# A PEER layer on one Trainium2 core: when the gathered pieces of v are added

## The chip, the cores and the metric

The kernel runs on one core of a Trainium2 chip. The metric is the device time of one execution in microseconds (us). It was measured in three runs, and their median counts.

## The reference, cut to what matters

The program computes two transformer blocks over 256 tokens of width 2048. Only the end of the second block matters here, a product-key expert layer (PEER). For each token the layer has picked 128 of 16384 experts (8 heads, 16 picks each) and gives each pick a weight:

```python
u = jnp.take(peer_u, i_blk, axis=0)
a = jax.nn.gelu(jnp.einsum("td,thkd->thk", x_blk, u)) * g_blk
v = jnp.take(peer_v, i_blk, axis=0)
return jnp.einsum("thk,thkd->td", a, v)
```

The result is added to x, and the sum is normalised (rmsnorm) and scaled by `g_final`. All data are 32-bit floats. `peer_v` has 16384 rows of 2048 elements, and the 256 tokens form two halves of 128.

## The kernel before, in words

The last stage is `peer_stage` (from L2208). It first computes the weights: GpSimd gathers a row of `peer_u` for each of the 256 (half, pick) pairs, and VectorE takes its dot product with h2 (`dot`, L2370). The sum over v is then computed in two ways, one for each half of v's columns:

- **Columns 0 to 1023, by TensorE.** The weights are laid out as a dense matrix `by_expert` (two halves, 128 rows of keys, 128 tokens). All of `peer_v`'s left columns are then streamed through as 128 slabs of 512 KB, and each slab is multiplied by its part of `by_expert` for both halves (`slab`, matmul on L2469). There are six slab buffers (`SLOTS`), and SyncE loads slab m once slab m - 6 has been used (L2288).
- **Columns 1024 to 2047, by VectorE.** GpSimd gathers, for each of the 256 (half, pick) pairs, one 1024-element piece per token (L2311, 512 KB in all). VectorE multiplies a piece by its weight per token and adds it to `summed`, shown in the profile as `x_and_pieces` (`add_piece`, L2409). There are eight piece buffers (`GR`): the gather of piece n waits until piece n - 8 has been added (`piece_used`). The first gather waits for the last dot product.

**Laying out the weights.** For every token one matmul of a one-hot column matrix and a weighted one-hot row matrix writes a 128x128 matrix into PSUM (`spread`, L2462). The one-hot tiles have eight slots, used as a low and a high group of four. The first half's weights are laid out earlier. For the second half there are 16 rounds of 8 tokens, and three engines share each round:

- ScalarE copies the low group's result out of PSUM (`read_out`, L2536), makes the next round's low group of columns (four Abs on L2520, one Relu on L2525), and then copies the high group's result.
- VectorE makes the low group of rows (`rows_by_vector`, L2342), the high group of columns (`cols_by_vector`, L2347) and the high group of rows (L2342). Each of these calls waits on `hot_used`, the count of spreads done, until its slots are free. Behind them it adds one piece, piece r in round r.
- TensorE does the eight spreads, low group first. It waits for the rows (`rows_hot`), the columns (`cols_hot`) and, before each group, for the PSUM bank to have been read (`read`).

The order on each engine is written out by hand. TensorE starts the slabs once all of `by_expert` has been read out. Behind the rounds VectorE adds pieces 16 to 255. When both are done it adds TensorE's result to x (`left`, L2427), ScalarE squares both parts (L2605, L2611), and the normalised result is written.

The right half of x comes back from DRAM into `summed` (issued on L2285), and the first add waits for it (`sums_in`). The left half of x and `g_final` are loaded when SyncE is at slab 64.

Of the kernel before, what the change touches and what calls it, by code (L numbers as in the profile page):

```python
# [26 lines left out]
P = 128  # L27
T = 256
NH = T // P
# [16 lines left out]
PICKS = PH * TOPK  # L46
# [2161 lines left out]
def peer_stage(core, block, p, peer_u, peer_v, counts, gain, out):  # L2208
# [19 lines left out]
    with ExitStack() as local:  # L2228
# [88 lines left out]
        def _(dve):  # L2317
# [21 lines left out]
            def rows_by_vector(at):  # L2339
                dve.wait_ge(hot_used, P + at + 4)  # L2340
                for n in range(at, at + 4):
                    nc.vector.tensor_scalar(row_hot[:, n % 8, :], iota, turned_keys[:, 0, n:n + 1],  # L2342
                                            turned_w[:, n:n + 1], ALU.is_equal, ALU.mult).then_inc(rows_hot, 1)

            def cols_by_vector(at):
                dve.wait_ge(hot_used, P + at + 4)
                nc.vector.tensor_tensor(col_hot[:, at % 8:at % 8 + 4, :], iota.unsqueeze(1).broadcast_to([P, 4, NKEYS]),  # L2347
                                        turned_keys[:, 1, at:at + 4].unsqueeze(2).broadcast_to([P, 4, NKEYS]),
                                        ALU.is_equal).then_inc(cols_hot[at % 8 // 4], 4)
# [32 lines left out]
            for u in range(UNITS):  # L2382
                for j in range(TOPK):
                    n = u * TOPK + j
# [19 lines left out]
            def add_piece(n):  # L2404
                dve.wait_ge(piece_landed[n % GR], n // GR * 16 + 16)
                if n >= NH:
                    dve.wait_ge(piece_used, n - NH + 1)
                half, c = n % NH, n % NH * PICKS + n // NH
                nc.vector.scalar_tensor_tensor(out=summed[:, half, :], in0=pieces[:, n % GR, :], scalar=weight[:, c:c + 1],  # L2409
                                               in1=summed[:, half, :], op0=ALU.mult, op1=ALU.add).then_inc(piece_used, 1)  # L2410

            for r in range(P // 8):
                rows_by_vector(8 * r)
                cols_by_vector(8 * r + 4)
                rows_by_vector(8 * r + 4)
                if r == 0:
                    dve.wait_ge(sums_in, 16)
                add_piece(r)
            for n in range(P // 8, NH * PICKS):
                add_piece(n)  # L2420

            dve.wait_ge(x_back, 16)
# [366 lines left out]
```

## Time and profile before

| what | value |
|---|---|
| median of 3 runs | 3127.6 us (3127.3 to 3127.68) |
| the profiled execution: its own time | 3130.38 us |
| its span | 3128.6 us |
| mean granted TensorE clock of the span | 0.901 |
| busy in the span: TensorE / VectorE / ScalarE / GpSimd | 2540.4 / 2132.0 / 1162.6 / 802.1 us |
| the 16 rounds of the second half's weights | 2576.6 to 2637.6 us |
| the slab matmuls | 2638.9 to 3078.6 us |
| the 256 adds of pieces | 2579.7 to 3114.2 us |

Times within the execution are counted from the start of the span. The median is 2.8 us under the profiled execution's own time. A sum of differences, read from the profile, is applied to the median. "Busy" adds up the instructions of an engine; an engine can be idle with nothing lost where another sets the time.

### The profile page before, as it was taken

The page shows a single profiled execution, that of the slowest core. Times are in us where ns is not written, and L with a number is a line of the kernel's source. Part 1 is how long each engine was busy: PE and PEld are TensorE (multiplying, and loading weights), DVE is VectorE, ACT ScalarE, POOL GpSimd, SP SyncE. Part 2 cuts the span into 40 slices and gives each one's busy share as a digit, 9 for nine tenths or more (in the row PEclk, how much of TensorE's full clock was granted, in tenths as well). Part 3 has the DMA queues.
Part 4 walks back from the last instruction along what each step waited for, and adds up shares of the span by engine and source line. Part 5 has one row for each costly group of instructions (what it writes and reads, how often), then busy time and mean ns, then how long its engine had stood idle before and what let it go on. Part 6 is the DMA issues. An engine that isn't in the chain of part 4 may idle for free. (4 is left out here: it accounts for less than half of the span.)

```text
span 3128.6 us, 32055 instructions
## 1 busy us (share of the span) xinstructions
PE 2540.4 (81%) x11369; PEld 1972.4 (63%) x11369; DVE 2132.0 (68%) x2958; ACT 1162.6 (37%) x1968; POOL 802.1 (26%) x563
## 2 busy tenths in 40 slices
PE   7998999999999999999999996454234006999993
PEld 6777878888888878888777896444233005444441
DVE  4997455455454565645446569999999988665668
ACT  4356454343434455535554442111299005000000
POOL 0000000010100000000000004666678865444445
PEclk9999999999999999999999998777555559999997
DMA  9543555556556546546335568999999996999998
GB/s 251 180 134 121 183 173 189 189 189 198 185 191 188 188 149 231 188 147 209 119 117 185 197 214 306 408 401 401 389 372 420 420 389 198 409 409 406 409 409 334
DMA packets 294495, 813.39 MB, mean 260 GB/s; under 512 B 33113, under 2 KB 73281, under 8 KB 260320
## 3 DMA queue, kind: packets, MB, share of 16 engines
q1 hardware_dynamic: 220400, 408.87, 38.9%
q0 software_dynamic: 73728, 402.69, 32.3%
q8 instruction: 75, 1.23, 0.2%
q14 instruction: 52, 0.43, 0.0%
q10 hardware_dynamic: 240, 0.18, 0.0%
HBM read 807.48 MB, written 4.19 MB: 259 GB/s over the span
## 5 line engine op out<-in xcount | busy, mean ns | idle before, releaser
L199 DVE TENSOR_TENSOR wl<-ring,wh 128x1024 fp32r<-128x1024 f32 (+2 forms) x616 | 731.6, 1229 | 641.5 <-ACT wh L194 638.9
L194 ACT CAST wh<-ring 128x1024 fp32r<-128x1024 f32 (+2 forms) x616 | 609.5, 1039 | 648.4 <-PE ps L215 587.3
L213 PE MATMUL ps<-wh,th 128*128 128x512 f32 (+1 forms) x1600 | 630.7, 394 | 10.8 <-DVE wl L199 6.0
L1965 POOL DMA_INDIRECT expert_rows<-in_peer_u,index x256 | 483.7, 1890 | 599.5 <-DVE wl L199 426.9
L215 PE MATMUL ps<-wh,tl 128*128 128x512 f32 (+1 forms) x1600 | 621.6, 388 | 0.0
L214 PE MATMUL ps<-wl,th 128*128 128x512 f32 (+1 forms) x1600 | 621.5, 388 | 0.0
L2370 DVE CUSTOM_DVE_ANT_0 junk<-expert_rows,h 128x2048 f32<-128x2048 f32 x236 | 532.3, 2289 | 22.9 <-DMA expert_rows<-in_peer_u,index 21.2
L2409 DVE SCALAR_TENSOR_TENSOR x_and_pieces<-expert_pieces,const,x_and_pieces 128x1024 f32<-128x1024 f32 x256 | 327.6, 1284 | 168.4 <-DMA expert_pieces<-in_peer_v,piece_index 79.5
L2469 PE MATMUL ps<-expert_slabs,by_expert 128*128 128x512 f32 x1024 | 439.7, 592 | 0.7 <-ACT by_expert L2536 0.7
L213 PEld LDWEIGHTS ps<-wh,th 128*128 128x128 f32 x1600 | 302.0, 189 | 77.1 <-issue 8.0
L2469 PEld LDWEIGHTS ps<-expert_slabs,by_expert 128*128 128x128 f32 x1024 | 194.5, 190 | 245.3 <-issue 244.4
L215 PEld LDWEIGHTS ps<-wh,tl 128*128 128x128 f32 x1600 | 301.4, 188 | 62.5
L214 PEld LDWEIGHTS ps<-wl,th 128*128 128x128 f32 x1600 | 301.7, 189 | 59.8
L709 POOL TENSOR_TENSOR square<-relu 128x512 f32<-128x512 f32 x32 | 48.4, 1534 | 662.6 <-ACT relu L664 662.6
L2462 PE MATMUL ps<-col_hot,row_hot 128*128 128x128 f32 x512 | 103.1, 371 | 127.1 <-ACT row_hot L2531 102.0
L213 PE MATMUL ps<-wh,fh 128*128 128x512 f32 x512 | 199.5, 390 | 0.0
L215 PE MATMUL ps<-wh,fl 128*128 128x512 f32 x512 | 199.2, 389 | 0.0
L214 PE MATMUL ps<-wl,fh 128*128 128x512 f32 x512 | 199.2, 389 | 0.0
L2478 PE MATMUL ps<-const,expert_rows 128*128 128x128 f32 x320 | 70.7, 412 | 153.4 <-DMA expert_rows<-in_peer_u,index 152.5
L2462 PEld LDWEIGHTS ps<-col_hot,row_hot 128*128 128x128 f32 x512 | 90.7, 268 | 139.7 <-ACT col_hot L2525 57.7
L2605 ACT ACTIVATE result<-x_and_pieces 128x1024 f32<-128x1024 f32 x2 | 2.1, 1057 | 472.8 <-DVE x_and_pieces L2409 472.7
L2311 POOL DMA_INDIRECT expert_pieces<-in_peer_v,piece_index x128 | 132.9, 1038 | 138.6 <-DVE x_and_pieces L2409 127.5
(347 smaller groups left out, 2978.7 us busy)
## 6 DMA issues: line engine op xcount, KB each, us to landing
ring<-in_w_in SPq DMA_DIRECT2D x80, 1024.0 KB, 5.0
ring<-in_w_up SPq DMA_DIRECT2D x64, 1024.0 KB, 5.5
ring<-in_w_down SPq DMA_DIRECT2D x64, 1024.0 KB, 5.0
expert_slabs<-in_peer_v SPq DMA_DIRECT2D x128, 512.0 KB
ring<-in_w_in SPq DMA_DIRECT2D x68, 512.0 KB, 4.9
ring<-in_w_out SPq DMA_DIRECT2D x32, 1024.0 KB, 5.0
ring<-in_w_peer_q SPq DMA_DIRECT2D x16, 1024.0 KB, 5.1
ring<-in_w_ukv SPq DMA_DIRECT2D x8, 1024.0 KB, 5.3
```

Source lines behind the costliest of these rows:

```text
L194: self.nc.scalar.copy(self.wh[:, i % 2, two, 0:w], self.ring[:, i, two, 0:w]).then_inc(self.high_ready, 1)
L199: self.nc.vector.tensor_tensor(self.wl[:, i % 2, two, 0:w], self.ring[:, i, two, 0:w], self.wh[:, i % 2, two, 0:w].bitcast(F32), ALU.subtr ...
L213: mm(o, hi, wh, start=start and k == 0, stop=False)
L214: mm(o, hi, wl, start=False, stop=False)
L215: last = mm(o, lo, wh, start=False, stop=stop and k == 3)
L1965: nc.gpsimd.indirect_dma_start(p.rows[:, n % GR, :], None, peer_u, bass.IndirectOffsetOnAxis(ap=p.index[:, n:n + 1], axis=0)).then_inc(p.l ...
L2311: nc.gpsimd.indirect_dma_start(pieces[:, n % GR, :], None, v_pieces, bass.IndirectOffsetOnAxis(ap=piece_at[n % NH][:, n // NH:n // NH + 1] ...
L2370: nc.vector.tensor_tensor_reduce(out=junk[:, k % 2, :], in0=rows[:, n % GR, :], in1=p.h2[:, n // PICKS, :], scale=1.0, scalar=0.0, op0=ALU ...
L2409: nc.vector.scalar_tensor_tensor(out=summed[:, half, :], in0=pieces[:, n % GR, :], scalar=weight[:, c:c + 1], in1=summed[:, half, :], op0= ...
L2462: mm(core.ps[:, 4 + i // 4, i % 4 * P:(i % 4 + 1) * P], row_hot[:, i, :], col_hot[:, i, :], start=True, stop=True).then_inc(hot_used, 1)
L2469: end = mm(core.ps[:, 2 * half + q, :], by_expert[:, half, m, :], slabs[:, m % SLOTS, q * 512:(q + 1) * 512], start=m == 0, stop=m == NKEY ...
L2478: last = nc.tensor.transpose(core.ps[:, c // 4, c % 4 * P:(c % 4 + 1) * P], src[:, c * P:(c + 1) * P], core.ident)
```

## The change

The adds leave the 16 rounds. All 256 of them stand behind the rounds, in the same order, and the wait for `sums_in` stands ahead of them. GpSimd, SyncE, ScalarE and TensorE have the same programs as before.

```diff
@@ -2413,10 +2413,8 @@
                 rows_by_vector(8 * r)
                 cols_by_vector(8 * r + 4)
                 rows_by_vector(8 * r + 4)
-                if r == 0:
-                    dve.wait_ge(sums_in, 16)
-                add_piece(r)
-            for n in range(P // 8, NH * PICKS):
+            dve.wait_ge(sums_in, 16)
+            for n in range(NH * PICKS):
                 add_piece(n)
 
             dve.wait_ge(x_back, 16)
```

## Rows read from the trace of the kernel before

**Rows 1.** The page, chain that ended last: shares of the span by line.
```profile
DMA expert_pieces<-in_peer_v,const 7%; POOL expert_rows L1965 6%; DMA expert_pieces<-in_peer_v,piece_index 5%; DVE junk L2370 3%; POOL expert_pieces L2311 2%; DVE x_and_pieces L2409 1%; DVE row_hot L2342 1%; PE ps L2051 1%; PE ps L2050 1%; PE ps L2049 1%; PE ps L213 1%; PE ps L214 1%; PE ps L215 1%; DMA expert_rows<-in_peer_u,index 1%; DVE one_hot L1941 0%
```
**Rows 2.** Windows: engines, TensorE clock and DMA over stretches of the last stage.
```profile
core 0: us, PE busy (x) PEld busy (x) DVE busy (x) ACT busy (x) POOL busy (x), PEclk, DMA share, GB/s
2576.60:2600.00 23.40, 15.59 (x96) 14.42 (x96) 23.05 (x60) 15.23 (x38) 16.24 (x12) 0.81 0.83 283
2600.00:2637.60 37.60, 20.61 (x157) 18.87 (x158) 37.60 (x101) 28.29 (x69) 9.36 (x10) 1.00 0.44 137
2637.60:2647.20 9.60, 8.93 (x25) 4.19 (x25) 9.60 (x9) 2.07 (x3) 8.09 (x1) 1.00 0.31 94
2647.20:2655.00 7.80, 7.80 (x20) 3.50 (x19) 1.30 (x2) 0.00 (x0) 5.97 (x7) 1.00 0.91 295
2655.00:3078.60 423.60, 423.60 (x988) 187.19 (x986) 262.95 (x205) 0.00 (x0) 198.93 (x206) 1.00 1.03 408
3078.60:3112.90 34.30, 0.00 (x0) 0.00 (x0) 33.32 (x27) 0.00 (x0) 21.41 (x21) 0.58 0.94 373
```
**Rows 3.** Groups by line, 2560 to 3130 us: adds and slab matmuls.
```profile
L2469 PE MATMUL ps<-expert_slabs,by_expert 128*128 128x512 f32 x1024 | 439.7, 592 | 0.7 <-ACT by_expert L2536 0.7
L2409 DVE SCALAR_TENSOR_TENSOR x_and_pieces<-expert_pieces,const,x_and_pieces 128x1024 f32<-128x1024 f32 x256 | 327.6, 1284 | 168.4 <-DMA expert_pieces<-in_peer_v,piece_index 79.5 <-DMA expert_pieces<-in_peer_v,const 78.9 <-issue 5.2
```
**Rows 4.** Timeline of ScalarE, one round: start, duration, instruction, idle before.
```profile
2621.83 0.59 ACT L2536 COPY by_expert<-ps 128x512 f32<-128x512 f32 x1 [0.84 <-PE ps L2462]
2622.31 1.28 ACT L2520 ACTIVATE col_hot<-const,turned_keys 128x128 f32<-128x128 f32 x4
2623.68 0.63 ACT L2525 ACTIVATE col_hot<-col_hot 128x512 f32<-128x512 f32 x1
2624.22 0.57 ACT L2536 COPY by_expert<-ps 128x512 f32<-128x512 f32 x1
2625.62 0.59 ACT L2536 COPY by_expert<-ps 128x512 f32<-128x512 f32 x1 [0.84 <-PE ps L2462]
```
**Rows 5.** Timeline of TensorE: a middle round, the last two, the first slab.
```profile
2597.92 2.02 PE L2462 MATMUL ps<-col_hot,row_hot 128*128 128x128 f32 x16 [1.77 <-ACT col_hot L2525]
...
2632.04 2.29 PE L2462 MATMUL ps<-col_hot,row_hot 128*128 128x128 f32 x16 [1.57 <-DVE row_hot L2342]
2635.83 2.36 PE L2462 MATMUL ps<-col_hot,row_hot 128*128 128x128 f32 x16 [1.50 <-DVE row_hot L2342]
2638.87 1.55 PE L2469 MATMUL ps<-expert_slabs,by_expert 128*128 128x512 f32 x3 [0.68 <-ACT by_expert L2536]
```
**Rows 6.** Timeline of VectorE: the last round, the burst of adds, the add behind it.
```profile
2633.71 1.27 DVE L2409 SCALAR_TENSOR_TENSOR x_and_pieces<-expert_pieces,const,x_and_pieces 128x1024 f32<-128x1024 f32 x1
2634.90 1.33 DVE L2342 TENSOR_SCALAR row_hot<-const,turned_keys,turned_weight 128x128 f32<-128x128 f32 x4
2635.94 0.68 DVE L2347 TENSOR_TENSOR col_hot<-const,turned_keys 128x512 f32<-128x512 f32 x1
2636.55 1.10 DVE L2342 TENSOR_SCALAR row_hot<-const,turned_keys,turned_weight 128x128 f32<-128x128 f32 x4
2637.57 9.64 DVE L2409 SCALAR_TENSOR_TENSOR x_and_pieces<-expert_pieces,const,x_and_pieces 128x1024 f32<-128x1024 f32 x8
2652.43 1.28 DVE L2409 SCALAR_TENSOR_TENSOR x_and_pieces<-expert_pieces,const,x_and_pieces 128x1024 f32<-128x1024 f32 x1 [5.22 <-DMA expert_pieces<-in_peer_v,piece_index]
```
**Rows 7.** Timeline of GpSimd: the gathers of pieces 22, 23 and 24.
```profile
2635.25 0.94 POOL L2311 DMA_INDIRECT expert_pieces<-in_peer_v,const  x1 [2.93 <-DVE x_and_pieces L2409]
2639.11 8.92 POOL L2311 DMA_INDIRECT expert_pieces<-in_peer_v,piece_index  x1 [2.93 <-DVE x_and_pieces L2409]
2648.34 0.94 POOL L2311 DMA_INDIRECT expert_pieces<-in_peer_v,const  x1 [0.30 <-issue]
```
**Rows 8.** Timelines of VectorE (two runs of adds) and GpSimd at the end.
```profile
3064.82 20.38 DVE L2409 SCALAR_TENSOR_TENSOR x_and_pieces<-expert_pieces,const,x_and_pieces 128x1024 f32<-128x1024 f32 x16 [1.14 <-DMA expert_pieces<-in_peer_v,const]
3086.15 28.07 DVE L2409 SCALAR_TENSOR_TENSOR x_and_pieces<-expert_pieces,const,x_and_pieces 128x1024 f32<-128x1024 f32 x22 [0.94 <-issue]
...
3086.32 1.93 POOL L2311 DMA_INDIRECT expert_pieces<-in_peer_v,piece_index  x1 [0.30 <-issue]
```

## The prediction

> **What bounds the kernel now.** I read the chain of waits first. Its largest line is the transfer of gathered pieces of v, 12% of the span under its two index names, while the adds themselves are only 1% of it [rows 1]. So near the end the pieces' data are waited for, and the reader should look for the stretch in which the DMA engines are full. The windows show it. From 2655 to 3078.6 us the DMA share is 1.03 at 408 GB/s, TensorE is busy throughout with the slabs, and VectorE only 263 of 424 us. From 3078.6 us on TensorE is idle, the share is 0.94, and VectorE is busy 33.3 of 34.3 us [rows 2]. Just ahead of that, in the 16 rounds, the DMA engines have room: 137 GB/s from 2600 to 2637.6 us [rows 2]. The adds in the rounds are what keeps the gathers going there, as each gather waits for a buffer that an add gives back.
>
> Two streams share the full stretch. The slabs go at TensorE's pace: 439.7 us for 128 of them [rows 3] is 3.43 us each, or 153 GB/s. The pieces get the rest, 255 GB/s. When the slabs are done, pieces are still owed: 22 adds took 28.07 us, 1.276 us each [rows 8], so from 3078.6 us to the end of the adds at 3114.2 us there are 28. The last add, not the last slab, sets the end. The last slab's result had been waiting for 36 us.
>
> Then I asked who sets the pace of the rounds. The busy shares are misleading here: VectorE is busy 37.60 of 37.60 us and ScalarE 28.29 [rows 2], so VectorE looks like the bound. The timelines say otherwise. ScalarE goes round in 3.79 us (2621.83 to 2625.62), and its chain is closed: read-out, four Abs, a Relu, then TensorE's low spreads, and the next read-out waits 0.84 us for these [rows 4]. A middle round of TensorE takes 2.02 us behind a wait of 1.77 us for ScalarE's columns [rows 5]. VectorE's round is 3.86 us (2633.71 to 2637.57), 1.19 us of it the add (2633.71 to 2634.90) [rows 6]. So VectorE is only 0.07 us a round slower than a ring that it isn't in. It falls behind slowly, and only the last rounds of TensorE wait for its rows, yet they still start 3.79 us apart (2632.04, 2635.83) [rows 5].
>
> **The change, part by part.** The sum is made against the profiled execution (own time 3130.38 us, span 3128.6 us), and the differences are applied to the median of 3127.6 us, 2.8 us lower.
>
> *Sixteen adds leave the rounds.* VectorE alone would save 16 x 1.19 = 19.0 us. Nearly all of it becomes waiting for slots, because the ring of ScalarE and TensorE stays at 3.79 us. What is left is the last round. There VectorE now needs only the end of round 14's spreads, 2632.04 + 2.29 = 2634.33 us [rows 5]. Then come the columns, 0.61 us (2635.94 to 2636.55), and the rows, 1.02 us (2636.55 to 2637.57) [rows 6]. With 0.1 us for the wait it reaches the adds near 2636.0 instead of 2637.57 us: 1.5 us earlier. In the full stretch slabs take 153 of 408 GB/s, so an earlier start of the pieces is worth some 0.6 of itself, at most all of it. I take -1.0 us, with bounds 0 and -1.5.
>
> *The slabs.* TensorE's last round no longer waits for the rows of VectorE: 2.36 us becomes some 2.0 [rows 5], and the first slab starts 0.3 us earlier. That shifts the end of the slabs to 3078.3 us, which isn't on the path. Nothing is counted.
>
> *The gathers stop in the rounds.* This is the price. Before, the gathers of pieces 8 to 22 were issued during the rounds, the last at 2635.25 us, and piece 23 is the one that meets the burst of eight adds [rows 6, 7]. After, no buffer is given back until the first add. Pieces 0 to 7 lie in the buffers, the same kind of burst adds them, and the gather that meets the burst is that of piece 8. So the state at the end of the rounds is the same, eight full buffers and six full slab buffers, but 15 pieces are behind. In the shared stretch nothing can make them up: the engines are at 408 GB/s and TensorE has no gap. They come out behind the slabs at 1.276 us each [rows 8]: 15 x 1.276 = +19.1 us. By bytes it is the same, 0.524 MB over 408 GB/s being 1.285 us [rows 2], +19.3. The lower bound is that the room behind the rounds takes part of them up: (408 - 94) x 9.6 + (408 - 295) x 7.8 = 3.9 MB [rows 2], 9.5 us, leaving +9.6. The upper bound is the rhythm of a burst followed by a restart, given as a rival below. I take +19.1, since 22 adds in a row ran at that pace.
>
> The DMA engines move 408 GB/s in the shared stretch [rows 2]. The Trainium skill, page "DMA: Bandwidth & Descriptors", section "Where 436 GB/s comes from", gives about 358 GB/s as what binds transfers from HBM. By that figure, an estimate from the page, 15 pieces would cost 22.0 us, and the time would be 3148.6 us. The trace's rate stands above the figure, and the sum goes by the trace.
>
> *The gather behind the burst.* It starts at 2639.11 us and lasts 8.92 us where others last 0.94 [rows 7]; it ends just behind the eight adds (2637.57 + 9.64 = 2647.21 us) [rows 6]. I read this as adds that follow each other without a gap keeping GpSimd out. After the change the burst again has eight adds, so the stall stays, and costs nothing new.
>
> *The wait for `sums_in`* moves behind the rounds. The first add at 2579.7 us shows that the data had landed by then. It costs 0. Behind VectorE's wait only adds are queued, and no other engine waits for it but GpSimd. The order of the adds and SyncE's queue are unchanged, and the arithmetic too.
>
> Sum: +19.1 - 1.0 = **+18.1 us**. 3127.6 + 18.1 = 3145.7 us, and the profiled span near 3146.7 us.
>
> **The rivals.** 0.2% of the time is 6.3 us, about what a measurement of this kernel can tell from no change.
>
> *A. VectorE sets the rounds.* For it: VectorE has no idle time from 2600 to 2637.6 us, and TensorE's last rounds wait for its rows [rows 2, 5]. Then the rounds shrink to 3.86 - 1.19 = 2.67 us, and burst and slabs start 19.0 us earlier. With +19.1 us for the pieces that is 3127.7 us, no change. Against it: ScalarE's own instructions take 0.59 + 1.28 + 0.63 + 0.57 = 3.07 us a round, and its round is 3.79 us with TensorE's part [rows 4].
>
> *B. The rounds fall to TensorE's own work,* the case on the other side. The place is the wait of 1.77 us ahead of each round of spreads [rows 5]. If it went with the adds, a round would be 2.02 us. 16 x (3.86 - 2.02) = 29.4 us come off, and 3127.6 + 19.1 - 29.4 = 3117.3 us. It decides from a round of 2.27 us down, where the saving passes 19.1 + 6.3 = 25.4 us. Against it stand ScalarE's 3.07 us of work and VectorE's 2.67 us. I give it next to nothing.
>
> *C. The gather behind the burst gets in after one add.* At 3086.32 us a gather that met an add lasted 1.93 us [rows 8]. If the one for piece 8 did too, the pieces would restart 8.92 - 1.93 = 7.0 us earlier, within the 9.5 us of room. That gives +11.1 us, 3138.7 us. For it: VectorE comes to the burst from another place, and small shifts decide who is first. Against it: the same eight adds, the same waits, and a stall over seven of them [rows 6, 7].
> The Trainium skill, page "SBUF — State Buffer", section "SBUF: two separate sides", has a rule for this: of a VectorE instruction with two SBUF inputs and a GpSimd one, whichever starts first holds the shared port for that whole instruction. By that rule the gather would wait for one add, as in C. The 1.93 us agree with it, the 8.92 us do not.
>
> *D. The adds behind the slabs lock the gathers out.* Behind the slabs VectorE has adds back to back, and now for 55 us instead of 36. If the burst's rhythm took over, eight adds and a restart would take 9.64 + 5.22 = 14.86 us [rows 6], 1.86 us a piece. For 28 + 15 = 43 pieces that is 43 x (1.86 - 1.276) = +25 us on top, 3170.8 us. Against it: 28 pieces went by at 1.276 us, and the one long gather, of 1.93 us, cost a gap of 0.94 us [rows 8].
>
> That the change doesn't do what it says I leave out: the order on VectorE is the program's own.
>
> **How the numbers follow.** The forecast gets 0.75, C 0.15, A 0.04, B 0.01, D 0.05. The time is the forecast's, 3145.7 us. The range is to reach C at 3138.7 and takes in the bounds of the terms: no credit and +19.3 give 3146.9, and some 3 us more are left for two or three gathers that meet adds at 0.94 us each [rows 8]. So 3138 to 3150 us, which leaves out A, B and D. Faster has B, 0.01. Within 0.2% is A, 0.04. Slower has the rest, 0.95.
>
> **What would show it.** Right: the rounds still take 3.79 us each and end near 2637 us, with VectorE now idle in each for over a microsecond, on TensorE. GpSimd issues eight gathers, then nothing until about 2637.5 us, and one gather of some 9 us. The DMA rate in the rounds falls below 137 GB/s, to near nothing in the later ones. The slabs begin at 2638.5 and end near 3078 us. Behind them about 43 adds, 1.28 us apart, with the last near 3132 us. Wrong: rounds of 2.7 us (A); a gather of 2 us behind the rounds (C); gaps of several microseconds between adds behind the slabs (D); or a rate in the shared stretch other than 408 GB/s, each 1% of which is 4 us.

## The result, and the profile after

The changed kernel takes 3146.8 us, the median of four runs (3143.24 to 3147.2), and the kernel before took 3127.64 us in four. The ratio is 1.0057, with a 95% interval of 1.0045 to 1.007, so the change costs 14 to 22 us. The forecast was 3145.7 us. Run again among the experiments, the changed kernel was at 3145.42 us beside 3128.01 us, the ratio again 1.0057 (1.0043 to 1.007). The profiled execution of the changed kernel has a span of 3144.7 us and a time of 3146.47 us.

In that execution the stage began 2.3 us earlier than in the one of before (TensorE's first spread of the second half is at 2574.78 us; it was at 2577.07). That comes from work ahead of the change. So all that follows is counted from this first spread to the end of the last add: 537.15 us before, 555.56 us after, **+18.4 us**. In the changed program the lines behind L2415 are two lower: the slab matmul is L2467, the spread L2460, the read-out L2534.

The windows of the changed kernel over the same stretches [rows 2]; the columns are the engines' busy time, the granted TensorE clock, and the DMA share and rate:

```profile
core 0: us, PE busy (x) PEld busy (x) DVE busy (x) ACT busy (x) POOL busy (x), PEclk, DMA share, GB/s
...
2600.00:2637.60 37.60, 20.69 (x161) 18.91 (x162) 28.16 (x86) 28.09 (x68) 1.58 (x1) 1.00 0.01 1
...
2655.00:3078.60 423.60, 421.87 (x983) 186.42 (x982) 264.28 (x207) 0.00 (x0) 199.84 (x206) 1.00 1.03 408
3078.60:3112.90 34.30, 0.00 (x0) 0.00 (x0) 33.36 (x27) 0.00 (x0) 26.37 (x27) 0.51 1.02 397
3112.90:3144.00 31.10, 0.00 (x0) 0.00 (x0) 26.89 (x36) 5.04 (x14) 8.21 (x9) 0.50 0.64 255
```

From 2600 to 2637.6 us the DMA engines moved 137 GB/s before, and now 1 GB/s. The shared stretch is as it was: 408 GB/s, 264 us of adds where it was 263. The room in the rounds has been given up, and what used it is paid for behind the slabs. There the DMA engines are full from 3078.6 us on, and VectorE adds without a pause beyond 3112.9 us.

The rounds themselves, on TensorE, ScalarE and VectorE (timelines of the changed kernel, to be held against [rows 4 to 6]):

```profile
2626.86 2.02 PE L2460 MATMUL ps<-col_hot,row_hot 128*128 128x128 f32 x16 [1.77 <-DVE row_hot L2342]
2630.65 2.02 PE L2460 MATMUL ps<-col_hot,row_hot 128*128 128x128 f32 x16 [1.77 <-DVE row_hot L2342]
2634.44 2.02 PE L2460 MATMUL ps<-col_hot,row_hot 128*128 128x128 f32 x16 [1.77 <-DVE row_hot L2342]
2637.14 28.16 PE L2467 MATMUL ps<-expert_slabs,by_expert 128*128 128x512 f32 x65 [0.68 <-ACT by_expert L2534]
```
```profile
2624.23 0.59 ACT L2534 COPY by_expert<-ps 128x512 f32<-128x512 f32 x1 [0.84 <-PE ps L2460]
...
2628.02 0.59 ACT L2534 COPY by_expert<-ps 128x512 f32<-128x512 f32 x1 [0.84 <-PE ps L2460]
...
2629.87 0.63 ACT L2523 ACTIVATE col_hot<-col_hot 128x512 f32<-128x512 f32 x1
```
```profile
2628.03 1.11 DVE L2342 TENSOR_SCALAR row_hot<-const,turned_keys,turned_weight 128x128 f32<-128x128 f32 x4 [1.05 <-PE ps L2460]
2629.05 0.68 DVE L2347 TENSOR_TENSOR col_hot<-const,turned_keys 128x512 f32<-128x512 f32 x1
2629.66 1.11 DVE L2342 TENSOR_SCALAR row_hot<-const,turned_keys,turned_weight 128x128 f32<-128x128 f32 x4
2631.82 1.12 DVE L2342 TENSOR_SCALAR row_hot<-const,turned_keys,turned_weight 128x128 f32<-128x128 f32 x4 [1.05 <-PE ps L2460]
...
2634.47 9.65 DVE L2409 SCALAR_TENSOR_TENSOR x_and_pieces<-expert_pieces,const,x_and_pieces 128x1024 f32<-128x1024 f32 x8
```

TensorE's rounds start 3.79 us apart, ScalarE's read-outs too. VectorE, which had no pause before, now waits 1.05 us a round for TensorE's spreads. TensorE's wait of 1.77 us is put down to `row_hot` here, but the name is inferred. The low group's rows for the round at 2630.65 us were ready at 2629.14 us (2628.03 + 1.11), while ScalarE's Relu for its columns ends at 2630.50 us (2629.87 + 0.63). The experiments with shorter rounds below settle who sets the pace.

The gathers, from GpSimd's timeline [rows 7]:

```profile
2582.20 0.93 POOL L2311 DMA_INDIRECT expert_pieces<-in_peer_v,piece_index  x1 [0.30 <-issue]
```
```profile
2636.02 8.91 POOL L2311 DMA_INDIRECT expert_pieces<-in_peer_v,const  x1 [52.89 <-DVE x_and_pieces L2409]
2645.24 0.94 POOL L2311 DMA_INDIRECT expert_pieces<-in_peer_v,piece_index  x1 [0.30 <-issue]
```

The gather of piece 7 is issued at 2582.20 us, and then nothing for 52.89 us. The gather of piece 8 meets the burst, as that of piece 23 did before, and lasts 8.91 us. So the state behind the rounds is the same, with 15 pieces more to come.

The end, on VectorE (adds x29 and x22) and TensorE [rows 8]:

```profile
3064.27 37.19 DVE L2409 SCALAR_TENSOR_TENSOR x_and_pieces<-expert_pieces,const,x_and_pieces 128x1024 f32<-128x1024 f32 x29 [0.48 <-DMA expert_pieces<-in_peer_v,piece_index]
3102.26 28.08 DVE L2409 SCALAR_TENSOR_TENSOR x_and_pieces<-expert_pieces,const,x_and_pieces 128x1024 f32<-128x1024 f32 x22 [0.80 <-DMA expert_pieces<-in_peer_v,const]
3130.26 2.48 DVE L2425 TENSOR_TENSOR x_left<-ps,x_left 128x512 f32<-128x512 f32 x4
```
```profile
3059.54 17.33 PE L2467 MATMUL ps<-expert_slabs,by_expert 128*128 128x512 f32 x40
```

The slabs end at 3076.87 us and the adds at 3130.34 us, 53.5 us later, where it was 36 (35.6). At 22 adds in 28.08 us, 1.276 us each, that is 42 pieces, 14 more than before. What sets this pace is not separated by any run: the DMA engines are full there (a share of 1.02), GpSimd starts a gather every 1.28 us (0.97 us and 0.30 us of issue) and waits for no add, and VectorE has no pause in the last 22 adds. The 1.276 us is the price of a piece behind the slabs as measured, and three engines stand near it.

### The profile page after: what moved, and what is told of

It reads as the page before. It is cut to its first block and busy times, and to the rows that moved or that the text cites. A ratio compares the mean times of both kernels' runs of the same rounds, so it can differ in the third digit from the quotient of the medians.

```text
span 3144.7 us, 32055 instructions
## 1 busy us (share of the span) xinstructions
PE 2540.4 (81%) x11369; PEld 1973.3 (63%) x11369; DVE 2134.6 (68%) x2958; ACT 1162.9 (37%) x1968; POOL 799.6 (25%) x563
## 5 line engine op out<-in xcount | busy, mean ns | idle before, releaser
L213 PE MATMUL ps<-wh,th 128*128 128x512 f32 (+1 forms) x1600 | 630.2, 394 | 10.8 <-DVE wl L199 6.0
L2467 PE MATMUL ps<-expert_slabs,by_expert 128*128 128x512 f32 x1024 | 439.7, 592 | 0.7 <-ACT by_expert L2534 0.7
L2467 PEld LDWEIGHTS ps<-expert_slabs,by_expert 128*128 128x128 f32 x1024 | 194.5, 190 | 245.3 <-issue 244.4
L214 PEld LDWEIGHTS ps<-wl,th 128*128 128x128 f32 x1600 | 301.5, 188 | 59.7
L2460 PE MATMUL ps<-col_hot,row_hot 128*128 128x128 f32 x512 | 103.8, 374 | 127.0 <-ACT row_hot L2529 102.0
L2311 POOL DMA_INDIRECT expert_pieces<-in_peer_v,const x128 | 133.0, 1039 | 193.7 <-DVE x_and_pieces L2409 160.2
L2460 PEld LDWEIGHTS ps<-col_hot,row_hot 128*128 128x128 f32 x512 | 91.6, 273 | 139.3 <-ACT col_hot L2523 57.7
```

Source lines behind the costliest of these rows:

```text
L213: mm(o, hi, wh, start=start and k == 0, stop=False)
L214: mm(o, hi, wl, start=False, stop=False)
L2311: nc.gpsimd.indirect_dma_start(pieces[:, n % GR, :], None, v_pieces, bass.IndirectOffsetOnAxis(ap=piece_at[n % NH][:, n // NH:n // NH + 1] ...
L2460: mm(core.ps[:, 4 + i // 4, i % 4 * P:(i % 4 + 1) * P], row_hot[:, i, :], col_hot[:, i, :], start=True, stop=True).then_inc(hot_used, 1)
L2467: end = mm(core.ps[:, 2 * half + q, :], by_expert[:, half, m, :], slabs[:, m % SLOTS, q * 512:(q + 1) * 512], start=m == 0, stop=m == NKEY ...
```

## The experiments

Each was timed beside the kernel before on the same chip. Where a profile is compared with another, the length is counted as above, from the first spread to the end of the last add; one execution differs from the next by a microsecond or two there.

| kernel | median, before beside it (us) | ratio (95%) | first spread to last add (us) |
|---|---|---|---|
| changed, again | 3145.42, 3128.01 | 1.0057 (1.0043 to 1.007) | 554.38 |
| buffers given back, no adds in the rounds | 3123.07, 3128.16 | 0.9983 (0.9974 to 0.9992) | 531.58 |
| the same, 16 extra adds later | 3123.89, 3128.16 | 0.9985 (0.9976 to 0.9994) | 531.80 |
| adds that give nothing back | 3142.49, 3128.16 | 1.0046 (1.0033 to 1.006) | 551.03 |
| adds in the last eight rounds | 3136.92, 3128.16 | 1.0029 (1.0017 to 1.004) | 545.41 |
| before, gaps in the burst | 3125.24, 3128.01 | 0.9987 (0.9978 to 0.9996) | 531.91 |
| changed, gaps in the burst | 3142.73, 3128.01 | 1.0044 (1.003 to 1.0057) | 551.76 |
| changed, ScalarE's work cut | 3136.12, 3128.01 | 1.0025 (1.0016 to 1.0034) | 544.73 |
| before, ScalarE's work cut | 3128.47, 3128.01 | 1.0001 (0.9992 to 1.001) | 536.44 |
| two adds a round | 3129.58, 3128.01 | 1.0005 (0.9996 to 1.0014) | 537.77 |
| two adds a round, gaps | 3127.44, 3128.01 | 0.9998 (0.9989 to 1.0007) | 534.66 |

**Is it the place of the gathers or the number of adds?** My theory: 15 gathers left a stretch with room for them. A rival: VectorE has 16 more adds behind the rounds, and these are the price. First the adds are taken out of the rounds while the buffers are still given back:

```diff
-                add_piece(r)
+                dve.wait_ge(piece_landed[r % GR], r // GR * 16 + 16)
+                nc.vector.memset(core.small[:, 60 + r % 2:61 + r % 2], 0.0).then_inc(piece_used, 1)
```

> The rounds add nothing, but VectorE gives a piece's buffer back in each round with a memset of one column, so the gathers go on in the rounds as in the kernel before. Pieces 0 to 15 are never added (that part of the sum is left out), and 240 adds stand behind the rounds, as before. If the 15 gathers that the change pushes out of the rounds are the whole price, nothing is left of the +18 us: 3126 to 3128 us, 1 us or so under the kernel before for VectorE's earlier arrival at the adds. If VectorE's adds had set the pace of the rounds (rival A), the rounds shrink to 2.7 us, the gathers of the rounds crowd together, and the time falls by up to 19 us, to 3109 us.

Then the same with 16 extra adds behind the rounds:

```diff
             for n in range(P // 8, NH * PICKS):
                 add_piece(n)
+                if n in range(40, 168, 8):
+                    k = (n - 40) // 8
+                    dve.wait_ge(piece_used, n + 1)
+                    nc.vector.scalar_tensor_tensor(out=summed[:, n % NH, :], in0=summed[:, n % NH, :], scalar=weight[:, n:n + 1],
+                                                   in1=summed[:, n % NH, :], op0=ALU.mult, op1=ALU.add).then_inc(extra, 1)
+                    dve.wait_ge(extra, k + 1)
```

> As the kernel that only gives buffers back in the rounds, with 16 extra adds of the same size among the adds in the shared stretch (behind every eighth piece from 40 to 160; they add x_and_pieces to itself times a weight, so the sum is another one). VectorE then has 256 adds behind the rounds, as after the change, but the gathers have kept their place. If the place of the gathers is the cause, VectorE's idle time in the shared stretch takes the extra adds, and the time is 3126 to 3129 us. If the number of adds behind the rounds is the cause, the time is near that of the changed kernel, 3145 to 3148 us.

Both are under the kernel before, by 0.17% and 0.15%, and as long as each other (531.58 and 531.80 us). Sixteen more adds behind the rounds cost 0.2 us by the lengths and 0.8 us by the medians, where VectorE has idle time. So the number of adds is not the cause, and the place of the gathers is. Both are lower than I expected, and GpSimd's timeline of the first says why: the gather that meets the burst got in.

```profile
2638.33 1.72 POOL L2311 DMA_INDIRECT expert_pieces<-in_peer_v,piece_index  x1 [2.85 <-DVE small L2417]
2640.36 0.94 POOL L2311 DMA_INDIRECT expert_pieces<-in_peer_v,const  x1 [0.30 <-issue]
```

It took 1.72 us instead of 8.92, and 280 GB/s were moved from 2640 to 2650 us. So of some 22 us between these two kernels and the changed one (3145.42 us) some 3 us may belong to this gather, by the medians of the kernels with gaps below, and the rest to the gathers that kept their place. Shorter rounds have no part in it: the first slab comes 64.8 and 64.5 us behind the first spread, before the change 61.8. The next experiment had the same surprise.

**Are the adds in the rounds free?** In the changed kernel, 16 adds are put back that give no buffer back:

```diff
                 rows_by_vector(8 * r + 4)
+                if r == 0:
+                    dve.wait_ge(sums_in, 16)
+                dve.wait_ge(piece_landed[r % GR], 16)
+                if r >= NH:
+                    dve.wait_ge(extra, r - NH + 1)
+                nc.vector.scalar_tensor_tensor(out=summed[:, r % NH, :], in0=pieces[:, r % GR, :],
+                                               scalar=weight[:, r % GR:r % GR + 1], in1=summed[:, r % NH, :],
+                                               op0=ALU.mult, op1=ALU.add).then_inc(extra, 1)
-            dve.wait_ge(sums_in, 16)
+            dve.wait_ge(extra, P // 8)
```

> The changed kernel with 16 further adds, one a round, at the old place; they add the eight pieces that have landed and give no buffer back (so these pieces are in the sum three times). The rounds have VectorE's work of before, and the gathers stand still as after the change. If the ring of ScalarE and TensorE paces the rounds, the adds cost only VectorE's later arrival, 1 to 1.5 us: 3147 to 3149 us. If taking the adds out of the rounds had brought something, it is lost again: 3155 us and more.

It is no slower than the changed kernel: its median is 2.9 us lower, though the intervals overlap, and my range is missed by 4.5 us. The adds in the rounds are free: its first slab starts 62.03 us behind the first spread, in the changed kernel 62.36 us. What lies under my range has another place: the gather of piece 8 got in again. Beside the changed kernel with gaps (below), in which it got in too, this one is level: 3142.49 and 3142.73 us.

```profile
2638.46 1.74 POOL L2312 DMA_INDIRECT expert_pieces<-in_peer_v,const  x1 [53.04 <-DVE x_and_pieces L2410]
2640.50 0.94 POOL L2312 DMA_INDIRECT expert_pieces<-in_peer_v,piece_index  x1 [0.30 <-issue]
```

What let it in is not shown. VectorE's adds of this burst start at 2636.90, 2638.10, 2639.30 and 2640.50 us, 1.20 apart, as they do in the changed kernel (2634.47, 2635.67, 2636.87, 2638.06), and in both the gather starts some 0.35 us into the second add. In one it is through in 1.74 us, in the other it waits for the last add.

**Is the price paid by the piece?** Adds only in the last eight rounds:

```diff
-                if r == 0:
+                if r == 8:
                     dve.wait_ge(sums_in, 16)
-                add_piece(r)
+                if r >= 8:
+                    add_piece(r - 8)
-            for n in range(P // 8, NH * PICKS):
+            for n in range(8, NH * PICKS):
```

> The kernel before with its adds in the last eight rounds only (pieces 0 to 7), the other 248 behind. At the end of the rounds 15 gathers are issued where it were 23, so 8 pieces are displaced, at 1.276 us each. Price by displaced piece: +10.2 us over the kernel before, 3137 to 3138.5 us. If the loss came with the first missing gathers or only with the last (a threshold), the time is near 3128 or near 3146 us.

+8.8 us by the medians and +8.3 us by the lengths for 8 displaced pieces, next to +17 to +19 for 15. My 3137 us was just missed on the low side. The price goes with the number of pieces, and neither threshold that I had named is there.

**Can gaps in the burst let the gather in?** This is rival C on purpose, on both kernels. The adds of pieces 16 to 23 (in the changed kernel 1 to 8) each wait for the one ahead of it:

```diff
-                    dve.wait_ge(piece_used, n - NH + 1)
+                    dve.wait_ge(piece_used, n if n in GAPS else n - NH + 1)
```

> The kernel before, where the adds of pieces 16 to 23 (the burst behind the rounds) each wait for the add ahead of it to end, which leaves a small gap between them. If adds without a gap keep the gather of piece 23 out, it now gets in after one add, 2 us instead of 8.9, and the DMA engines are full some 7 us sooner: 3120 to 3122 us. If the gather is slow for another reason (its first use after a pause, a full ring), the time stays within 1 us of the kernel before, 3127.6 us.

> The changed kernel with the same gaps in its burst (pieces 1 to 8). If adds without a gap keep the gather of piece 8 out: 7 us less than the changed kernel, 3139 to 3141 us, what rival C priced. If not: 3146 to 3148 us.

GpSimd and VectorE in the kernel before with gaps (timelines):

```profile
2640.65 1.93 POOL L2312 DMA_INDIRECT expert_pieces<-in_peer_v,piece_index  x1 [2.93 <-DVE x_and_pieces L2410]
2642.88 1.09 POOL L2312 DMA_INDIRECT expert_pieces<-in_peer_v,const  x1 [0.30 <-issue]
```
```profile
2639.10 17.24 DVE L2410 SCALAR_TENSOR_TENSOR x_and_pieces<-expert_pieces,const,x_and_pieces 128x1024 f32<-128x1024 f32 x13
```

The gather lasts 1.93 us instead of 8.92, in the changed kernel 1.74 us, and thirteen adds follow without a stop where eight were followed by a pause of 5.22 us. With the gaps, adds start 1.39 us apart instead of 1.20. In both kernels the gather got in where it had not without them. As it also got in in three kernels without a gap, two of two doesn't prove that the gaps did it, but the effect of getting in can be read. The price was mis-sized, and both kernels missed the ranges I gave, by 3 and by 2 us. Over the 17.4 us behind the start of the burst, the windows give for the kernel before with gaps and for the changed kernel with gaps:

```profile
2639.10:2648.70 9.60, 8.93 (x26) 4.19 (x25) 8.97 (x8) 2.27 (x4) 6.53 (x6) 1.00 0.61 203
2648.70:2656.50 7.80, 7.80 (x20) 3.50 (x19) 7.43 (x7) 0.00 (x0) 5.97 (x7) 1.00 1.01 403
```
```profile
2635.20:2644.80 9.60, 8.93 (x33) 4.91 (x34) 8.97 (x9) 2.92 (x5) 6.57 (x6) 1.00 0.52 169
2644.80:2652.60 7.80, 7.80 (x20) 3.50 (x19) 7.04 (x6) 0.00 (x0) 5.97 (x7) 1.00 0.98 372
```

203 x 9.6 + 403 x 7.8 = 5.1 MB, where the kernel before moved 94 x 9.6 + 295 x 7.8 = 3.2 MB [rows 2]. The 1.9 MB are 4.6 us at 408 GB/s, not 7.0. I had counted the time by which the gathers restart earlier as if the engines were full all that time; in the first 9.6 us they reach only 203 GB/s. The medians give -2.8 us (1.3 to 6.9 us by the interval) for the kernel before, the lengths -5.2 us. In the changed kernel it is -2.7 us by the medians, with intervals that overlap, and by the lengths -3.8 us from its first profile and -2.6 us from its second.

**Who sets the pace of the rounds?** ScalarE makes one Abs of four for the low columns in the second half's rounds:

```diff
-                    for i in range(4):
+                    for i in range(4 if 0 in which else 1):
...
-                                             bias=turned_keys[:, w, bass.ds(t + n, 1)]).then_inc(distant, 1)
+                                             bias=turned_keys[:, w, bass.ds(t + n, 1)]).then_inc(distant, 1 if 0 in which else 4)
```

> The changed kernel, where ScalarE makes only one Abs of four in the second half's rounds (three columns of four in the low group are left as they were, so that part of the weights is wrong). The ring of ScalarE and TensorE is 0.9 us a round shorter, 2.9 us. If that ring paces the changed kernel's rounds, they fall from 3.79 to about 2.9 us, burst and slabs start 13 us earlier, and the time falls by about as much: 3132 to 3135 us. If VectorE paces them, the time stays at 3146 to 3148 us.

> The kernel before with the same cut in ScalarE's work. Its VectorE needs 3.86 us a round whatever ScalarE does, so if the ring and VectorE stand side by side at 3.79 and 3.86 us, nothing is gained: 3127 to 3128 us, and the step from this kernel to the changed one with the cut is only +5 us or so instead of +18. If the ring alone paced the kernel before, it would gain 13 us too, to 3114 us.

TensorE's rounds in the changed kernel with the cut:

```profile
2617.72 2.02 PE L2460 MATMUL ps<-col_hot,row_hot 128*128 128x128 f32 x16 [0.90 <-ACT col_hot L2523]
2620.64 2.02 PE L2460 MATMUL ps<-col_hot,row_hot 128*128 128x128 f32 x16 [0.90 <-ACT col_hot L2523]
2623.55 2.02 PE L2460 MATMUL ps<-col_hot,row_hot 128*128 128x128 f32 x16 [0.90 <-ACT col_hot L2523]
```

They start 2.92 us apart instead of 3.79. The burst starts 49.0 us behind the first spread instead of 59.7, and the length falls by 10.8 us from the changed kernel's first profile. The median falls by 9.3 us (3145.42 to 3136.12). I had expected 11 to 14 us. The burst came only 10.7 us earlier and the first slab 11.5 us, in part because the first four rounds shrank by 1.9 us together. They run in part at TensorE's lower clock, and in the third ScalarE waited 3.05 us and TensorE 2.90 us, which they did not in the changed kernel's first profile; for what they waited is not shown. The same cut in the kernel before brings nothing (ratio 1.0001, 0.9992 to 1.001), since VectorE needs 3.86 us a round there. The cut speeds up the changed kernel, and not the one before. So after the change the ring of ScalarE and TensorE sets the pace, and before it VectorE was level with it.

**How far does filling the room go?** The other direction, two adds in each round:

```diff
-                add_piece(r)
-            for n in range(P // 8, NH * PICKS):
+                add_piece(2 * r)
+                add_piece(2 * r + 1)
+            for n in range(P // 4, NH * PICKS):
```

> The kernel before with two adds in each round (pieces 0 to 31), 224 behind. The rounds are then VectorE's, 3.86 + 1.2 = 5.06 us, so burst and slabs start 19 us later, while 16 pieces more are gathered in the rounds, worth 16 x 1.276 = 20.4 us. Price by displaced piece and ring: -1 us, 3126 to 3129 us, no change that can be told; 12 adds or so are left behind the slabs. If the rounds' own length didn't count (or adds in them were free beyond the first), 3108 to 3112 us.

> As the kernel with two adds in each round, with gaps between the adds of the burst (pieces 32 to 39). The gaps let the first gather behind the rounds in and gave 3 us before; both effects together: 3122 to 3125 us. If the room behind the rounds is already used here, the gaps give nothing.

```profile
2626.08 2.46 DVE L2409 SCALAR_TENSOR_TENSOR x_and_pieces<-expert_pieces,const,x_and_pieces 128x1024 f32<-128x1024 f32 x2
...
2631.12 2.46 DVE L2409 SCALAR_TENSOR_TENSOR x_and_pieces<-expert_pieces,const,x_and_pieces 128x1024 f32<-128x1024 f32 x2
```
```profile
2577.00:2656.30 79.30, 51.84 (x250) 46.15 (x251) 78.20 (x174) 43.52 (x106) 69.15 (x34) 0.72 0.73 221
```

The rounds are VectorE's, 5.04 us, and the first slab starts at 2658.48 us, 81.3 us behind the first spread where it was 61.8. The DMA engines move 221 GB/s in them, still not 408. The time is that of the kernel before, within the interval (ratio 1.0005, 0.9996 to 1.0014). The 16 further pieces gathered and the 19.5 us of longer rounds cancel, as worked out; 3129.58 us is 0.6 us above the range I gave. TensorE's lower clock held for more than half of this time, too (0.72 in the mean). The gather that met the burst lasted 6.70 us here. With gaps the time is 2.1 us less, 2.4 us above the range I gave, and the intervals overlap, so that the gain of the gaps is not shown here.

The changed kernel once more, beside these:

> The changed kernel itself once more, beside the others of this call. 15 displaced pieces at 1.276 us less VectorE's earlier arrival: 18 us over the kernel before, if the gather of piece 8 is kept out by the burst again (a gather of 8.9 us). If it gets in after one add (1.7 us), some 4 to 5 us less, +14 us, as the kernel with further adds in the rounds showed.

+17.4 us by the medians, with the long gather again:

```profile
2636.03 8.92 POOL L2311 DMA_INDIRECT expert_pieces<-in_peer_v,const  x1 [52.53 <-DVE x_and_pieces L2409]
```

The fastest kernel that computes the whole sum is the one before with gaps in the burst: 3125.24 us, 0.9987 (0.9978 to 0.9996) of the kernel before. It beats both, by little.

## Why the prediction was right, point by point

*What bounds the kernel.* Right. The DMA engines are full in the shared stretch at 408 GB/s before and after, the last add sets the end, and work that VectorE does in its idle time there costs next to nothing (16 extra adds: 0.2 us by the lengths, 0.8 us by the medians).

*The price of the displaced gathers,* +19.1 us for 15 pieces. Right. GpSimd stopped for 52.89 us behind the eighth gather, and the pieces came out behind the slabs 1.276 us apart. Eight displaced pieces cost 8.3 to 8.8 us. With the gathers kept in the rounds and the adds out of them, the whole loss is gone. One thing is less exact than I put it: the state behind the rounds isn't quite the same. Piece 22, the last of the 15, was issued in the rounds, but most of its data moved behind them (see the restart below).

*Sixteen adds leave the rounds for nearly nothing.* Right in kind: rounds of 3.79 us, VectorE waiting 1.05 us in each. The size of VectorE's earlier arrival was off. It reached the burst 59.69 us behind the first spread, after 60.50 us: 0.8 us earlier, not 1.5, and the first slab came 0.6 us later, not 0.3 us earlier. One cause fits both. TensorE ran one more round at its lower clock, and such a round is 4.71 us long instead of 3.79. I had taken the clock's rise to be the same. In the changed kernel's second profile the burst came 59.31 us behind the first spread, 1.2 us earlier than before, so the term depends on the execution.

*The restart behind the rounds.* I said that the stall stays and costs nothing new. The stall stayed, 8.91 us, but over the 17.4 us from the start of the burst the changed kernel moved less:

```profile
2634.50:2644.10 9.60, 8.93 (x32) 4.92 (x33) 9.60 (x9) 2.93 (x5) 8.08 (x1) 1.00 0.18 50
2644.10:2651.90 7.80, 7.80 (x20) 3.49 (x19) 1.26 (x2) 0.00 (x0) 5.97 (x7) 1.00 0.74 276
```

50 x 9.6 + 276 x 7.8 = 2.6 MB instead of 3.2 MB, 1.4 us of full rate. Not all of it comes on top of the 15 pieces. These are the first 4.0 us of the burst, before and after:

```profile
2637.57:2641.57 4.00, 3.33 (x12) 1.70 (x12) 4.00 (x5) 2.08 (x4) 2.46 (x1) 1.00 0.26 92
2634.47:2638.47 4.00, 3.33 (x19) 2.48 (x20) 4.00 (x5) 2.83 (x5) 2.45 (x1) 1.00 0.00 0
```

The 92 x 4.0 = 0.37 MB, 0.9 us of full rate, are data of piece 22, whose gather was issued at 2635.25 us [rows 7]; the next slab load is issued only at 2642.60 us. This piece is one of the 15. Counted once, it leaves 0.5 us for the restart. With 0.8 x 0.6 = 0.5 us for VectorE's arrival the terms give 19.1 - 0.5 + 0.5 = 19.1 us, where the profile has 18.4. The last transfers, before and after, show where the rest lies:

```profile
3108.20:3110.20 2.00, 0.00 (x0) 0.00 (x0) 2.00 (x2) 0.00 (x0) 0.00 (x0) 0.50 0.81 322
3110.20:3112.20 2.00, 0.00 (x0) 0.00 (x0) 2.00 (x3) 0.00 (x0) 0.00 (x0) 0.50 0.08 31
3125.30:3127.30 2.00, 0.00 (x0) 0.00 (x0) 2.00 (x2) 0.00 (x0) 0.00 (x0) 0.50 0.90 358
3127.30:3129.30 2.00, 0.00 (x0) 0.00 (x0) 2.00 (x3) 0.11 (x1) 0.00 (x0) 0.50 0.08 31
```

At 408 GB/s in one piece, (322 + 31) x 2.0 = 0.71 MB take 1.7 us and (358 + 31) x 2.0 = 0.78 MB take 1.9 us. So the transfers would end at 3109.9 us before and at 3127.2 us after, from the first spread 532.9 and 552.4 us: 19.6 us later, a little more than the terms say. The last add ends 4.3 us behind this point before, and only 3.1 us behind it after, and that takes 1.2 us off again. Why the adds end closer to the data is not shown. So that +18.1 comes within 0.3 us of the profile is in part luck: what it has too low before the last transfer (the arrival of VectorE, the restart, and 0.5 us that no term has) is 1.5 us, and the closer end takes 1.2 us off.

*The wait for `sums_in`.* Nothing was seen of it: no pause stands ahead of the burst.

*The rivals.* A and B fell with the rounds of 3.79 us. D fell too: 51 adds ran at the end with one pause of 0.8 us among them. C didn't occur in the changed kernel, in two profiles of two (8.91 and 8.92 us), but what it describes did in experiments. As the prediction put it, it was worth 7.0 us; by the medians it is some 3 us, by the profiles 3 to 5 us.

## What to carry to other kernels

Work on an engine that waits anyway is free, and moving it away gains nothing; but ask what its end releases. Here an add also gave a buffer back, and so kept a transfer going in a stretch where the DMA engines had room. What is moved out of such a stretch is paid for piece by piece behind the stretch where they have none. And when the busy share of an engine is 100% but a ring of two others turns at nearly the same pace, its work can be taken away without any gain.

## What the runs showed of the hardware

**Adds can keep a gather out for several adds, and need not.** A gather of 0.94 us took 8.91 or 8.92 us beside the burst of eight adds in the kernel before, the changed kernel (both profiles), the one with adds in the last eight rounds and the two with ScalarE's work cut, and ended some 0.8 us behind the burst. With two adds a round it took 6.70 us beside five adds. It took 1.72 to 1.93 us in the two kernels that give buffers back, the one with adds that give nothing back, and the two with gaps. In the one with adds that give nothing back, the gathers behind it took 0.94 us each while the burst went on, its adds then 1.24 us apart. In the rounds with two adds, every other gather took some 3.1 us, over two adds:

```profile
2611.10 3.12 POOL L2311 DMA_INDIRECT expert_pieces<-in_peer_v,piece_index  x1 [0.31 <-issue]
2614.53 1.32 POOL L2311 DMA_INDIRECT expert_pieces<-in_peer_v,const  x1 [0.30 <-issue]
```

The Trainium skill, page "SBUF — State Buffer", section "SBUF: two separate sides", says that of a VectorE instruction with two SBUF inputs and a GpSimd one that reads SBUF, whichever starts first holds the shared port for the whole instruction. By this rule a gather would wait for one add; the 1.93 us agree with it, the 3.1, 6.70 and 8.92 us do not. At the end of the kernel the gathers took 0.97 us beside adds that were each 1.276 us apart instead of 1.2. What decides whether a gather gets in between two adds is not settled.

**TensorE's clock rises at another point in each execution.** Before the rounds it has been idle for 152.57 us but for one matmul, and the granted clock is 0.50 from 2560 us to the first spread, which is 1.2 GHz: eight spreads take 3.75 us, at the full 2.4 GHz they take 2.02 us. The third round already ran at the full clock in the kernel before, in the changed one only the fourth, and in the changed kernel's second profile the second, but there it was back at 0.50 from 2585.2 to 2591.2 us; it fell in the third round, while TensorE waited for 1.21 us. A round at the lower clock takes 0.9 us more. In the kernel with two adds a round, whose spreads stand further apart, the mean granted clock of the rounds was 0.72.
